# A depthwise convolution's work dealt out anew between the engines of one core

**Profiler page.** One profiled execution on the slowest core, in us unless ns is written; L12 is line 12 of the kernel. 1 busy time (PEld: TensorE's weight loads), 2 busy tenths in 40 slices (PEclk: granted clock), 3 DMA queues, 4 the chain that ended last, 5 costly groups with the idle time before them and its releaser, 6 DMA issues.

```text
span 2757.9 us, 48858 instructions
## 1 busy us (share of the span) xinstructions
PE 2620.5 (95%) x17562; PEld 2570.7 (93%) x17562; DVE 1493.9 (54%) x2187; ACT 1166.3 (42%) x1939; POOL 274.9 (10%) x224
## 2 busy tenths in 40 slices
PE   8889697999999999999989989899999999999996
PEld 7888597999999999999978979899999999999996
DVE  6888756544443344454466755654444334444555
ACT  7777635443332333343345433353343223443332
POOL 4888401000000000000010000100000000000001
PEclk9999798999999999999999968999999999999998
DMA  8444243444454344445433312434445434444542
GB/s 271 116 117 127 65 152 99 148 148 152 151 169 146 128 152 149 147 157 177 142 127 112 107 47 97 139 114 148 147 147 174 151 132 144 146 151 151 169 148 78
DMA packets 115061, 382.38 MB, mean 139 GB/s; under 512 B 29472, under 2 KB 29856, under 8 KB 114720
## 3 DMA queue, kind: packets, MB, share of 16 engines
q1 hardware_dynamic: 95328, 373.20, 41.4%
...
...
## 4 chain that ended last, share of the span: by engine, by line
PE 85%; POOL 8%; DVE 3%; ACT 2%; issue 1%; POOLq 0%; DMA 0%; ACTq 0%; DVEq 0%; SPq 0%
PE acc L377 26%; PE acc L379 26%; PE acc L378 26%; POOL taps_pool L311 8%; PE acc L403 1%; PE acc L404 1%; PE acc L405 1%; DVE xr L1021 1%; ACT xr L728 1%; PE ot L665 0%; PE ot L667 0%; PE pt L564 0%; DVE rows L1034 0%; ACT xh L732 0%; PE pt L496 0%
## 5 line engine op out<-in xcount | busy, mean ns | idle before, releaser
L377 PE MATMUL acc<-xh,w_hi 128*128 128x320 f32 x3968 | 1236.1, 312 | 27.0 <-DVE w_lo L991 25.7
L379 PE MATMUL acc<-xh,w_lo 128*128 128x320 f32 x3968 | 1230.1, 310 | 0.0
L378 PE MATMUL acc<-xl,w_hi 128*128 128x320 f32 x3968 | 1229.7, 310 | 0.0
L685 ACT CAST w_hi<-w_raw 128x1024 fp32r<-128x1024 f32 (+1 forms) x648 | 699.0, 1117 | 556.2 <-PE acc L379 529.0
L991 DVE TENSOR_TENSOR w_lo<-w_raw,w_hi 128x1024 fp32r<-128x1024 f32 (+1 forms) x648 | 828.5, 1318 | 158.6 <-ACT w_hi L685 158.6
L377 PEld LDWEIGHTS acc<-xh,w_hi 128*128 128x128 f32 x3968 | 748.5, 189 | 41.9 <-DVE w_lo L991 32.4
L378 PEld LDWEIGHTS acc<-xl,w_hi 128*128 128x128 f32 x3968 | 748.6, 189 | 0.4
L379 PEld LDWEIGHTS acc<-xh,w_lo 128*128 128x128 f32 x3968 | 748.2, 189 | 0.0
L377 PE MATMUL acc<-hh,w_hi 128*128 128x320 f32 x1408 | 434.9, 309 | 0.0
L378 PE MATMUL acc<-hl,w_hi 128*128 128x320 f32 x1408 | 434.0, 308 | 0.0
L379 PE MATMUL acc<-hh,w_lo 128*128 128x320 f32 x1408 | 434.0, 308 | 0.0
...
## 6 DMA issues: line engine op xcount, KB each, us to landing
w_raw<-in_up SPq DMA_DIRECT2D x352, 512.0 KB, 4.3
w_raw<-in_down SPq DMA_DIRECT2D x128, 704.0 KB, 4.7
w_raw<-in_w_in SPq DMA_DIRECT2D x64, 512.0 KB, 5.9
w_raw<-in_w_out SPq DMA_DIRECT2D x32, 512.0 KB, 4.5
w_raw<-in_w_q SPq DMA_DIRECT2D x32, 512.0 KB, 4.8
w_raw<-in_w_o SPq DMA_DIRECT2D x32, 512.0 KB, 4.1
w_raw<-in_w_kv SPq DMA_DIRECT2D x8, 512.0 KB, 4.0
...
```

The source lines that it names most:

```text
L377: pe.matmul(out, wh, hi[:, k, :], start=first, stop=False)
L378: pe.matmul(out, wh, lo[:, k, :], start=False, stop=False)
L379: mm = pe.matmul(out, wl, hi[:, k, :], start=False, stop=last)
L685: act.copy(w_hi[:, slot, 0:n], w_raw[:, slot, 0:n]).then_inc(hi_ready, 1)
```

**Old kernel.**

| | us |
|---|---|
| time, median of three runs | 2750.94 |
| the three runs | 2749.96, 2750.94, 2757.99 |
| span of the profiled execution | 2757.9 |
| w_in stage in it, to the last tile's moments | about 316 |

**Reference program.**

```python
def causal_dwconv(u, prev, w, bias):
    ext = jnp.concatenate([prev.astype(u.dtype), u], axis=1)
    y = lax.conv_general_dilated(ext, w[:, None, :], (1,), 'VALID',
                                 dimension_numbers=('NWC', 'WIO', 'NWC'), feature_group_count=u.shape[-1])
    return y + bias, ext[:, -(w.shape[0] - 1):]

def conformer_conv(x, prev, w_in, b_in, w_dw, b_dw, g_n, b_n, w_out, b_out):
    a, gate = jnp.split(x @ w_in + b_in, 2, axis=-1)
    u = a * jax.nn.sigmoid(gate)
    u, new_prev = causal_dwconv(u, prev, w_dw, b_dw)      # 31 taps per channel
    u = jax.nn.silu(layer_norm(u, g_n, b_n))
    return u @ w_out + b_out, new_prev
```

**Modification.** The w_in stage's work is dealt out anew.

- GpSimd takes over `split_lo` of the w_in weights from tile 1 on and of w_out's first two chunks. VectorE keeps those of tile 0 and of w_out's second group. GpSimd's 13 adds per tile go; in their place it adds 4 products of ScalarE in two steps (`add_products`: 640 columns, then 320).
- VectorE does taps 0 to 26 (27 of 31), ScalarE multiplies taps 27 to 30. Tap 0 adds the shift from pt[1], tap 1 the bias; tap 26 writes conv_y, and two more adds bring in GpSimd's sum and the second PSUM sum. The last six taps of tile i-1 (`LATE_TAPS`) stand behind the gate of tile i, and tile i's first 21 behind them.
- `u_seg` and `prods` have two buffers, so that tile i+1 can be built while tile i is read. The state's semaphore is one per buffer.
- ScalarE's square of tile i-2 moves ahead, between the casts of tile i; the cast of slot 3 stands behind u_seg.
- In tile 2 the shift's matmul stands behind the whole first group, and VectorE's corrections of tiles 0 and 1 behind tile 2's gate.
- For the last tile ScalarE writes 12 diagonal matrices of tap weights into free columns of w_raw, TensorE does taps 15 to 26 with them into pt[0], VectorE does taps 0 to 14 and adds pt[0].

The diff, cut to its core; most of the lines that go stand in the kernel above and are left out here.

```diff
-POOL_TAPS = 13
-DVE_TAPS = CW - POOL_TAPS
+ACT_TAPS = 4
+DVE_TAPS = CW - ACT_TAPS
+DVE_STEPS = DVE_TAPS + 1
+POOL_STEPS = 2
+PE_TAPS = 12
+LATE_TAPS = 6
...
-                nc.sbuf_tensor("u_seg", [P, NSEG, SEGW], F32) as u_seg, \
+                nc.sbuf_tensor("u_seg", [P, 2, NSEG, SEGW], F32) as u_seg, \
                 nc.sbuf_tensor("hist", [P, KD, NB, HIST], F32) as hist, \
-                nc.sbuf_tensor("prods", [P, POOL_TAPS, T], F32) as prods, \
-                nc.sbuf_tensor("taps_pool", [P, T], F32) as taps_pool:
+                nc.sbuf_tensor("prods", [P, 2, ACT_TAPS, T], F32) as prods:
...
+        def tap_diag(n):
+            return w_raw[:, n // 3, (8 + n % 3) * P:(9 + n % 3) * P]
...
         def _(pool):
...
+            def split_lo(p, ip, par_):
+                for j in range(2):
+                    slot, n = 2 * par_ + j, p.kt * P
+                    pool.wait_ge(hi_ready, chunk(p, ip, par_, j) + 1)
+                    pool.tensor_tensor(w_lo[:, slot, 0:n], w_raw[:, slot, 0:n], w_hi[:, slot, 0:n],
+                                       ALU.subtract).then_inc(lo_ready, 1)
+            def add_products(i, buf):
+                pool.wait_ge(prod_ready, ACT_TAPS * (i + 1))
+                pool.tensor_tensor(prods[:, buf, 0:2, :], prods[:, buf, 0:2, :], prods[:, buf, 2:4, :], ALU.add
+                                   ).then_inc(pool_steps, 1)
+                pool.wait_ge(pool_steps, POOL_STEPS * i + 1)
+                pool.tensor_tensor(prods[:, buf, 0, :], prods[:, buf, 0, :], prods[:, buf, 1, :], ALU.add
+                                   ).then_inc(pool_steps, 1)
+            def conv_step(i, buf):
+                split_lo(ph["w_in"], i + 1, 0)
+                split_lo(ph["w_in"], i + 1, 1)
+                add_products(i, buf)
+            pool.wait_ge(lo_ready, 4)
+            conv_step(0, 0)
             pool.dma_start(ffn_in[:, :, :, :], io["ffn_state"][0]).then_inc(ffn_in_loaded, 16)
             pool.dma_start(io["kc_out"], io["k_cache"][:, NQ:WINDOW, :]).then_inc(kv_saved, 16)
             pool.dma_start(io["vc_out"], io["v_cache"][:, NQ:WINDOW, :]).then_inc(kv_saved, 16)
...
+            conv_step(1, 1)
+            with pool.Fori(1, KD // 2 - 1) as ii:
+                conv_step(2 * ii, 0)
+                conv_step(2 * ii + 1, 1)
+            conv_step(KD - 2, 0)
+            split_lo(after["w_in"], 0, 0)
+            add_products(KD - 1, 1)
...
+            project_group(p, 2, 0, xh, xl)
             pe.wait_ge(tables_loaded, 32)
             pe.wait_ge(conv0_done, 1)
             pe.matmul(pt[0][:, 0:T], ones_tile, conv_y[:, 0, :], start=True, stop=True).then_inc(shift_ready, 1)
...
             project_group(p, 2, 1, xh, xl)
             add_moments(0)
             with pe.Fori(3, KD) as ip:
...
                 project_group(p, ip, 1, xh, xl)
                 add_moments(ip - 2)
...
+            pe.wait_ge(useg_built, KD)
+            pe.wait_ge(diag_ready, PE_TAPS)
+            for n in range(PE_TAPS):
+                tap = DVE_TAPS - PE_TAPS + n
+                mm = pe.matmul(pt[0][:, 0:T].rearrange("p (s q) -> p s q", q=SEG), tap_diag(n),
+                               u_seg[:, 1, :, tap:tap + SEG], start=(n == 0), stop=(n == PE_TAPS - 1))
+            mm.then_inc(pe_taps_done, 1)
+            add_moments(KD - 2)
...
+            def glu(i, buf, half, end=False, first=False):
                 act.wait_ge(multiplied, group_done(p, i, 0))
                 act.activation(work[:, 0, :], acc[0][:, 0:T], ACT.Sigmoid, bias=par("b_in")[:, i + KD, :]
                                ).then_inc(bank_read[0], 1)
                 split_next(p, i, 0, end, chunks=(1,) if first else (0, 1))
+                if not (isinstance(i, int) and i < 2):
+                    conv_square(i - 2, first=isinstance(i, int) and i == 2)
+                if end:
+                    for n in range(PE_TAPS):
+                        tap = DVE_TAPS - PE_TAPS + n
+                        act.activation(tap_diag(n), ident, ACT.Identity, scale=par("w_dw")[:, i, tap:tap + 1]
+                                       ).then_inc(diag_ready, 1)
+                else:
+                    split_next(p, i, 1, end, chunks=(0,))
+                act.wait_ge(bank_read[1], bank_count(p, i))
+                if not (isinstance(i, int) and i < 2):
+                    act.wait_ge(dve_taps, DVE_STEPS * (i - 1))
+                    act.wait_ge(prod_ready, ACT_TAPS * (i - 1))
+                    act.wait_ge(state_saved[buf], 16 * half)
+                if isinstance(i, int):
+                    act.wait_ge(hist_loaded, 16 if first else 32)
+                windows = bass.AP(u_pad[:, :].tensor, 0, [u_pad[:, :].ap[0], [SEG, PSEG], [1, SEGW]])
+                act.copy(u_seg[:, buf, 0:PSEG, :], windows)
+                act.copy(u_seg[:, buf, PSEG:NSEG, 0:HIST], hist[:, i, :, :])
+                act.copy(u_seg[:, buf, PSEG:NSEG, HIST:SEGW],
+                         u_pad[:, HIST + SEQ:HIST + T].rearrange("p (n q) -> p n q", q=NQ)).then_inc(useg_built, 1)
                 if not end:
...
+                    split_next(p, i, 1, end, chunks=(1,))
                 act.wait_ge(useg_built, i + 1)
...
+                act.dma_start(io["conv_state_out"][:, i], u_seg[:, buf, PSEG - 1:NSEG, SEG:SEGW]
+                              ).then_inc(state_saved[buf], 16)
+                for n in range(ACT_TAPS):
                     tap = DVE_TAPS + n
...
+                    act.activation(prods[:, buf, n, :].rearrange("p (s q) -> p s q", q=SEG),
+                                   u_seg[:, buf, :, tap:tap + SEG], ACT.Identity,
+                                   scale=par("w_dw")[:, i, tap:tap + 1]).then_inc(prod_ready, 1)
                 act.activation(xr[:, i, :], xr[:, i, :], ACT.Identity, bias=par("b_out")[:, i, :], scale=ALPHA)
...
             act.wait_ge(rhs_ready, NBT)
...
+            glu(0, 0, 0, first=True)
+            glu(1, 1, 0)
+            glu(2, 0, 1)
+            glu(3, 1, 1)
+            with act.Fori(2, KD // 2 - 1) as ii:
+                glu(2 * ii, 0, ii)
+                glu(2 * ii + 1, 1, ii)
+            glu(KD - 2, 0, KD // 2 - 1)
+            glu(KD - 1, 1, KD // 2 - 1, end=True)
+            conv_square(KD - 2)
+            split_hi(after[p.name], 0, 1, chunks=(0,))
             act.activation(rstd[:, 0:1], const("eps"), ACT.Sqrt)
...
             conv_square(KD - 1)
+            act.wait_ge(state_saved[0], 8 * KD)
+            act.wait_ge(state_saved[1], 8 * KD)
...
+            def conv_taps(i, buf, taps, n_taps=DVE_TAPS):
                 sums = [b[:, 0:T].rearrange("p (s q) -> p s q", q=SEG) for b in sc]
                 w = par("w_dw")[:, i, :]
...
+                early = isinstance(i, int) and i < 2
+                steps = DVE_STEPS * i
+                for tap in taps:
+                    u = u_seg[:, buf, :, tap:tap + SEG]
+                    if tap == 0:
+                        dve.wait_ge(useg_built, i + 1)
+                        if not (isinstance(i, int) and i == 0):
+                            dve.wait_ge(dve_taps, steps)
+                        if early:
+                            dve.tensor_scalar(sums[0], u, w[:, 0:1], None, ALU.mult).then_inc(dve_taps, 1)
+                        else:
+                            dve.scalar_tensor_tensor(sums[0], u, w[:, 0:1],
+                                                     pt[1][:, 0:T].rearrange("p (s q) -> p s q", q=SEG),
+                                                     ALU.mult, ALU.add).then_inc(dve_taps, 1)
+                    elif tap == 1:
+                        if isinstance(i, int) and i in (1, 2):
+                            dve.wait_ge(conv0_done, i)
+                        elif not early:
+                            dve.wait_ge(shifted, i)
+                        dve.tensor_scalar(sums[1], u, w[:, 1:2], par("b_dw")[:, i, :], ALU.mult, ALU.add
+                                          ).then_inc(dve_taps, 1)
+                    elif tap < n_taps - 1:
+                        dve.wait_ge(dve_taps, steps + tap - 1)
+                        dve.scalar_tensor_tensor(sums[tap % 2], u, w[:, tap:tap + 1], sums[tap % 2],
+                                                 ALU.mult, ALU.add).then_inc(dve_taps, 1)
+                    else:
+                        dve.wait_ge(pool_steps, POOL_STEPS * (i + 1))
+                        dve.wait_ge(dve_taps, steps + tap)
+                        dve.tensor_tensor(sc[1][:, 0:T], sc[1][:, 0:T], prods[:, buf, 0, :], ALU.add
+                                          ).then_inc(dve_taps, 1)
+                        y = conv_y[:, i, :].rearrange("p (s q) -> p s q", q=SEG)
+                        dve.scalar_tensor_tensor(y, u, w[:, tap:tap + 1], sums[0], ALU.mult, ALU.add
+                                                 ).then_inc(dve_taps, 1)
+                        dve.wait_ge(dve_taps, steps + n_taps + 1)
+                        last = n_taps < DVE_TAPS
```

(93 more changed lines are left out.)

58 lines of the change are left out of this document (12 added, 46 removed).

**Estimate beforehand.** A ring of GpSimd's adds and VectorE was taken to bound the w_in stage; TensorE would bound it afterwards. +1.4 (start) - 34.7 (twelve tiles) - 9.0 (end) = -42.3 us, giving 2709 us, range 2702 to 2727.

**After the run.** Run time went down by 1.5%.

The changed kernel takes 2711.19 us, median of four runs (2710.9 to 2717.5), against 2752.86 for the kernel before in four (the three shown ahead and a fourth): a ratio of 0.985, 95% interval 0.9833 to 0.9866. The prediction was 2709 us, 2702 to 2727; the forecast case came about. The profiled execution has a span of 2714.6 us, where 2715.6 was worked out.

A forecast was written before the change was run, and what follows sets the result against it.

The forecast's parts named there:

- the forecast case: Whole kernel: the worked-out gain arrives, 2703 to 2717 us; chance 0.73.
- The steady tile: w_in stage, twelve tiles: each costs TensorE's 15.16 us instead of 18.05, 34.7 us less.
- The delivery by slots: Steady w_in tile: GpSimd's splits of the four slots reach TensorE with at least 3.9 us of cover.
- The start: First w_in tiles: a new wait ahead of moments(0) and slow clock make tile 4 start 1.4 us later.
- The 0.6 us stall of tile 2: Start of w_in stage: GpSimd's first split of tile 2 done at 41.2, wanted by TensorE at 40.6.
- the slow clock: TensorE after its idle time ahead of moments(0): between nothing and 3.2 us lost, 1.6 us taken.
- The end: End of w_in stage: last moments start 12.3 us after moments(13), not 21.3, so 9.0 us less.
- (a): Steady w_in tile: another engine becomes the bound, GpSimd at 3.4 us a split giving 2725 us; chance 0.15.
- (c): w_in stage: shared SBUF port makes GpSimd's splits hold off VectorE, 27.0 us a tile, 2851 us; chance 0.04.
- (b): w_in stage: the ring only changes its name, 4 us a split, 18.9 a tile, 2754 us; chance 0.04.
- (d): w_in stage's start and end are cheaper: no clock loss, 7 us of counted waits absent, 2700 us; chance 0.04.

The follow-up runs named there:

- last_dve: Changed kernel with VectorE doing all 27 taps of the last tile, without TensorE's 12 taps and ScalarE's diagonals: 2719.22 us, ratio 0.9871.
- pool_plus2304: Changed kernel with idle GpSimd adds of 1536 and 768 more columns per tile, on columns nobody uses: 2743.47 us, ratio 0.9956.
- sums_sbuf: Changed kernel with VectorE's two running sums in SBUF instead of PSUM: 2843.81 us, ratio 1.0324.

**Why the prediction was right.**

**The steady tile.** TensorE 15.16 us predicted, 15.15 measured: the term that carries the sum, and the row of the first FFN was the right place to read it, since it is the same group at full clock with nobody late. GpSimd: 2.53 a split predicted, 2.41 measured (mean of 62), so no price of writing fp32r shows; 12.8 a tile predicted, 15.15 less its waits of 1.28 and 1.77 is 12.1. VectorE: 14.2 predicted, 15.15 - 1.11 = 14.04 measured. The delivery by slots held: no wait for GpSimd's `w_lo` or for its sum shows. Twelve tiles: 34.7 predicted, 34.5 measured.

**The start** came out as forecast, +1.4 against +1.3, by two errors that happen to cancel. The 0.6 us stall of tile 2 did not come: GpSimd's faster splits ended the first one of that tile at 40.4 (38.03 and a quarter of 9.53), 0.2 us before TensorE wanted it, not 0.6 after. So moments(0) started at 60.84, not 61.4. In turn the slow clock cost more than the 1.6 us that I chose between 0 and 3.2. The stretches before and behind the idle time:

```profile
50.00:55.00 5.00, 5.00 (x36) 5.00 (x35) 4.97 (x11) 0.30 (x1) 2.45 (x2) 1.00 0.84 130
61.00:65.50 4.50, 4.50 (x13) 3.72 (x14) 1.88 (x5) 4.50 (x8) 3.08 (x2) 0.50 0.30 79
66.00:78.00 12.00, 12.00 (x84) 12.00 (x83) 7.58 (x17) 4.92 (x8) 8.57 (x6) 1.00 0.49 118
```

After 5.38 us idle the granted clock is 0.50 (1.2 GHz) until about 65.6, then 1.00 (2.4 GHz). From moments(0) to moments(1) 17.51 us go by, where a steady tile takes 15.15: 2.36 lost. That is the term that was mis-sized: I took it close to the 1.4 us of a turn with 2.77 us idle, while the 5.38 us lie about half way between these and the 8.17 us of the earlier trace rows, and the loss about half way between 1.4 and 3.2.

**The end** was 12.3 us, as predicted, with each time within 0.3: u_seg's taps on TensorE at 262.74 (263), done by 270 (270 to 273), the last moments at 273.57 (273.5). `last_dve` confirms the mechanism.

**The rivals.** (a) and (c) are mechanisms that the chip has; the prediction's reasons against them, the cost of the split and the PSUM input, were the right ones, and `pool_plus2304` and `sums_sbuf` show what each does once its condition is met. (c) at its full price (27.0 a tile, 2851) comes close to the time of `sums_sbuf`, 2843.81, but by luck: a tile of it takes 23.9, with VectorE held off by the splits and hardly by the sums, and 34 us that (c) does not count are lost ahead of tile 4's gate (128.15 against 93.82). (b) and (d) did not occur. In (a) and (b) the prediction charges GpSimd's adds 2.9 us a tile, where its own working has 1.63 + 0.88 + 0.14 = 2.65; that moves the 2725 of (a) to 2722 and no conclusion.

**The median.** 42 us taken from the median of the three runs gave 2709; the medians of four differ by 41.7, and that of the kernel before rose from 2750.94 to 2752.86 with the fourth run. So 2 us of the miss are in the base.
